# The group norm behind a recurrent scan: its variance summed over whole rows, root and reciprocal taken on whole tiles

## The diff under test

The variance is now summed by the matmul with `headones` over the whole rows of squares, as the mean is, so the sum stands on every partition of its head. ScalarE takes the root of two PSUM tiles of 128x512 into `sq_n`, VectorE the reciprocal of both halves there, and the product with `y` follows in the same step. The columns, the spreading copy and the transposes go, and the norm has five steps for six.

```diff
@@ -3638,7 +3638,7 @@
     over_i = lambda x: x.rearrange("p (c i) -> p c i", c=NC)
     quarter = lambda g: y_wkv[:, :, g * 256:(g + 1) * 256]
     gn_spread = mem.sq_n[:].rearrange("p n t -> p (n t)")
-    GN_STEPS, GAP = 6, 4
+    GN_STEPS, GAP = 5, 4
     BEFORE_SCAN = GAP + NPAIR + 1
 
     def recurrence(ends, scan, norm):
@@ -3734,20 +3734,11 @@
                     t.matmul(ps[:], headones[:], quarter(g)[:, 2 * m:2 * m + 2, :], start=True, stop=True).then_inc(
                         *So.T.up("mean", g, m))
             if j == 2:
-                ps = tile_of(t, "two", "var", g)
-                t.wait_ge(*A.of("sq", g))
-                for n in range(8):
-                    last = t.matmul(ps[:, 2 * n:2 * n + 2], mem.sq_n[:, n // 2, n % 2 * P:(n % 2 + 1) * P], headsel,
-                                    start=True, stop=True)
-                last.then_inc(*So.T.up("var", g))
-            if j == 4:
                 for m in range(2):
-                    ps = tile_of(t, "two", "gn", g, m)
-                    t.wait_ge(*So.V.of("col", g))
-                    for i in range(4):
-                        last = t.transpose(ps[:, i * P:(i + 1) * P], gn_spread[:, (4 * m + i) * P:(4 * m + i + 1) * P],
-                                           ident[:])
-                    last.then_inc(*So.T.up("gn", g, m))
+                    ps = tile_of(t, "two", "var", g, m)
+                    t.wait_ge(*A.of("sq", g))
+                    t.matmul(ps[:], headones[:], mem.sq_n[:, 2 * m:2 * m + 2, :], start=True, stop=True).then_inc(
+                        *So.T.up("var", g, m))
 
         yield from recurrence(ends, scan, norm)
 
@@ -3772,13 +3763,15 @@
             if j == 1:
                 s.wait_ge(*So.V.of("centre", g, 1))
                 if g:
-                    s.wait_ge(*So.T.of("gn", g - 1, 1))
+                    s.wait_ge(*So.V.of("scaled", g - 1, 1))
                 s.activation(mem.sq_n[:], quarter(g), ACT.Square).then_inc(*So.A.up("sq", g))
             if j == 2:
-                s.wait_ge(*So.T.of("var", g))
-                s.activation(mem.gn_col[:], psum.tile("var", g)[:, 0:16], ACT.Sqrt, bias=gn_eps_col,
-                             scale=1.0 / 64).then_inc(*So.A.up("std", g))
-                psum.drained(So.A, "var", g)
+                for m in range(2):
+                    s.wait_ge(*So.T.of("var", g, m))
+                    s.activation(mem.sq_n[:, 2 * m:2 * m + 2, :],
+                                 psum.tile("var", g, m)[:].rearrange("p (n t) -> p n t", n=2), ACT.Sqrt,
+                                 bias=gn_eps_col, scale=1.0 / 64).then_inc(*So.A.up("std", g, m))
+                    psum.drained(So.A, "var", g, m)
 
         yield from recurrence(ends, idle, norm)
 
@@ -3837,17 +3830,13 @@
                         *So.V.up("centre", g, m))
                     psum.drained(So.V, "mean", g, m)
             if j == 3:
-                v.wait_ge(*So.A.of("std", g))
-                v.reciprocal(mem.gn_col[:], mem.gn_col[:]).then_inc(*So.V.up())
-                v.wait_ge(*So.V.last())
-                v.tensor_copy(spread_out(gn_spread), by_heads(mem.gn_col)).then_inc(*So.V.up("col", g))
+                for m, ym in halves_:
+                    std = mem.sq_n[:, 2 * m:2 * m + 2, :]
+                    v.wait_ge(*So.A.of("std", g, m))
+                    v.reciprocal(std, std).then_inc(*So.V.up())
+                    v.wait_ge(*So.V.last())
+                    tt(v, ym, ym, std, ALU.mult).then_inc(*So.V.up("scaled", g, m))
             if j == 4:
-                v.wait_ge(*So.A.of("sq", g))
-                for m, ym in halves_:
-                    v.wait_ge(*So.T.of("gn", g, m))
-                    tt(v, ym, ym, two(psum.tile("gn", g, m)), ALU.mult).then_inc(*So.V.up("scaled", g, m))
-                    psum.drained(So.V, "gn", g, m)
-            if j == 5:
                 v.wait_ge(*So.V.of("scaled", g, 1))
                 for p in range(NPAIR):
                     ts(v, y[:, p, :], y[:, p, :], vec["ln_x_w_2"][:, p:p + 1], vec["ln_x_b_2"][:, p:p + 1], ALU.mult,
```

## The program it belongs to

```python
y = wkv7_scan(r, decay, k, v, -kk, kk * a)
mean = jnp.mean(y, axis=-1, keepdims=True)
var = jnp.mean(jnp.square(y - mean), axis=-1, keepdims=True)
y = ((y - mean) * lax.rsqrt(var + GN_EPS)).reshape(B, S, RWKV_DIM)
y = y * ln_x_w.astype(f32) + ln_x_b.astype(f32)
...
y = (y + bonus.reshape(B, S, RWKV_DIM)).astype(z.dtype) * g
```

## Where the time went without the edit

| what | value |
|---|---|
| median of 3 runs | 2709.16 us (2704.68 to 2712.22) |
| the profiled execution, its time and its span | 2704.42 us, 2702.6 us |
| TensorE matmuls (PE), busy over the span | 2623.6 us, 97% |
| VectorE (DVE), busy over the span | 1797.1 us, 66% |
| ScalarE (ACT), busy over the span | 983.2 us, 36% |
| PE share of the chain that ended last | 83% |
| 1602 to 1610 us: PE / DVE / ACT busy | 7.60 / 2.92 / 4.45 us |
| 1610 to 1616 us: PE / DVE / ACT busy | 5.72 / 5.00 / 2.13 us |
| 1616 to 1630 us: PE / DVE / ACT busy | 12.36 / 9.93 / 3.50 us |

### Profiler output for the unedited kernel

The page is one execution under the profiler, slowest core; times in us unless marked ns, Lnnn a source line. Parts: engine busy times, 40 slices in busy tenths (PEclk is TensorE's granted clock), DMA queues, the critical chain, the costliest instruction groups (busy, mean ns, idle before and its releaser), DMA issues.

```text
span 2702.6 us, 37725 instructions
## 1 busy us (share of the span) xinstructions
PE 2623.6 (97%) x15032; PEld 2126.6 (79%) x15032; DVE 1797.1 (66%) x2308; ACT 983.2 (36%) x1344; POOL 434.4 (16%) x393
## 2 busy tenths in 40 slices
PE   7989999999999999999999999999999999999998
PEld 5777888888888888877777677678888888888876
DVE  7895776777667565446554765744698887765554
ACT  5353443333333421024444533422342323333422
POOL 2001122222200000000144312103112221000211
PEclk8999999999999999999999999999999999999999
DMA  5332223232498523245557534144234348986401
GB/s 196 51 114 101 78 87 113 98 113 102 149 340 290 173 94 119 78 138 161 167 159 219 121 126 142 48 152 144 94 113 168 141 159 295 336 313 211 153 26 63
DMA packets 303021, 401.93 MB, mean 149 GB/s; under 512 B 66336, under 2 KB 180896, under 8 KB 300800
## 3 DMA queue, kind: packets, MB, share of 16 engines
q1 hardware_dynamic: 302848, 399.53, 43.9%
HBM read 278.51 MB, written 121.21 MB: 148 GB/s over the span
## 4 chain that ended last, share of the span: by engine, by line
PE 83%; DVE 6%; issue 2%; ACT 2%; DMA 1%; SPq 0%; DVEq 0%; ACTq 0%
PE bank L939 8%; PE bank L940 8%; PE bank L942 8%; PE bank L2025 6%; PE bank L2026 6%; PE bank L2027 6%; PE bank L916 6%; PE bank L918 6%; PE bank L917 6%; PE bank L3422 2%; PE bank L2646 2%; PE bank L2647 1%; PE bank L2648 1%; PE bank L3452 1%; PE bank L3711 1%
## 5 line engine op out<-in xcount | busy, mean ns | idle before, releaser
L939 PE MATMUL bank<-hi,hi 128*128 128x512 f32 x1008 | 392.9, 390 | 2.1 <-ACT kept L2081 1.4
L183 DVE TENSOR_TENSOR w_lo<-w_raw,w_hi 128x2048 fp32r<-128x2048 f32 (+4 forms) x123 | 257.5, 2107 | 139.0 <-ACT w_hi L482 84.3
L2025 PE MATMUL bank<-w_hi,w_hi 128*128 128x512 f32 x756 | 294.3, 389 | 1.0 <-DVE w_lo L183 1.0
L2026 PE MATMUL bank<-w_lo,w_hi 128*128 128x512 f32 x756 | 294.1, 389 | 0.0
L2027 PE MATMUL bank<-w_hi,w_lo 128*128 128x512 f32 x756 | 294.1, 389 | 0.0
L916 PE MATMUL bank<-op_hi,w_hi 128*128 128x512 f32 x608 | 238.2, 392 | 0.1
L918 PE MATMUL bank<-op_hi,w_lo 128*128 128x512 f32 x608 | 237.1, 390 | 0.0
L917 PE MATMUL bank<-op_lo,w_hi 128*128 128x512 f32 x608 | 237.0, 390 | 0.0
L183 POOL TENSOR_TENSOR sq_sum<-sq_sum,sq 128x1024 f32<-128x1024 f32 (+1 forms) x33 | 70.5, 2136 | 988.9 <-ACT sq L759 987.4
L940 PE MATMUL bank<-block_lo,hi 128*128 128x512 f32 x576 | 224.1, 389 | 0.0
L942 PE MATMUL bank<-hi,block_lo 128*128 128x512 f32 x576 | 224.1, 389 | 0.0
(11 more groups left out here) (524 smaller groups left out, 5511.5 us busy)
## 6 DMA issues: line engine op xcount, KB each, us to landing
f_scratch<-f_out SPq DMA_DIRECT2D x189, 256.0 KB, 2.0
w_raw<-f_scratch SPq DMA_DIRECT2D x42, 1024.0 KB, 9.5
w_raw<-in_w_ffn_down SPq DMA_DIRECT2D x28, 1024.0 KB, 5.6
record<-record_scratch SPq DMA_DIRECT2D x16, 1024.0 KB, 5.2
block<-in_w_ffn_up SPq DMA_DIRECT2D x16, 1024.0 KB, 5.4
w_raw<-in_w_down SPq DMA_DIRECT2D x14, 1024.0 KB, 5.5
w_raw<-in_w_in SPq DMA_DIRECT2D x13, 1024.0 KB, 6.0
block<-in_w_gate SPq DMA_DIRECT2D x11, 1024.0 KB, 5.3
```

The lines of the kernel that those rows point to most:

```text
L183: return e.tensor_tensor(out, x, y, op)
L939: t.matmul(ps[:], w.hi(q, n)[:, j, :], x.hi(i, n)[:, j, :], start=start, stop=False, skip_group_check=more)
L2025: t.matmul(ps[:], ws[0][:, j, wc], xs[0][:, j, :], start=start, stop=False, skip_group_check=more)
L2026: t.matmul(ps[:], ws[0][:, j, wc], xs[1][:, j, :], start=False, stop=False, skip_group_check=more)
```

## Timing with the edit

The kernel now needs 0.96% more time.

| kernel | median of 3 runs | profiled execution, time and span |
|---|---|---|
| before | 2709.16 us (2704.68 to 2712.22) | 2704.42 us, 2702.6 us |
| after | 2732.66 us (2731.53 to 2735.78) | 2732.66 us, 2730.9 us |

The change makes the kernel slower by 23.5 us: ratio 1.0096, 95% interval 1.008 to 1.0112.

What follows compares the result with a forecast made beforehand. TensorE was taken to bound the attention stage, waiting on VectorE's copy behind two wide reciprocals. TensorE 5.6 us later, less a little given back, was taken as 5 us a quarter: 2709 + 4 x 5 = 2729 us, range 2717 to 2740.

Steps and rivals of the forecast that it cites:

- The reciprocal's price: On VectorE in the norm: 512 elements a partition estimated at 3.0 to 3.6 us, two in one step.
- The wait: First quarter's scan matmuls: VectorE held about 7 us longer before the copy of us, TensorE some 5.6 us later.
- The fourth quarter: Attention stage: the forecast took 5 us in each of four quarters, 4 x 5 = 20 us.
- The sum: Whole kernel: 5 us a quarter, 4 x 5 = 20 us, so 2709 + 20 = 2729 us.
- What the later step gives back: Later norm step: products leaving it give a little back, since TensorE had short waits there; no separate size.
- The saving on TensorE: Attention stage: transposes' 5.0 us go, whole-row variance matmuls 7.8 us for 7.9, saving some 1.2 us a quarter.
- The other side: VectorE's wide reciprocal takes 0.7 us for 512, VectorE isn't held: 2704 us; faster by over 0.3% given chance 0.05.
- wider roots: On ScalarE in the norm: the two wider roots fall into its idle time; no cost given.

## Afterwards

### Why the prediction was right

The forecast was slower, 2729 us between 2717 and 2740. Measured were 2732.66 us against 2709.16.

- **The main cause.** It is the reciprocal's length on VectorE. The 512 elements a partition took 3.35 us, twice in one step of the norm and in each of four quarters, ahead of what TensorE's next matmul needs. With a copy of 0.42 us in the reciprocal's place, and all else of the change left in, the kernel took 2702.7 us against 2707.1 for the kernel before beside it. With two such reciprocals added to the kernel before and nothing else changed, it took 2738.1.
- **The reciprocal's price.** Worked out from the rows of 16 and 32 elements, it was 3.0 to 3.6 us. It measured 3.35 us, 6.25 ns an element and 4.8 times the product of the same shape (3346 for 692 ns). The Trainium skill, "VectorE: DVE Perf Modes", section "First, the fixed hardware budget", says that the reciprocal is an iterative division with a repeat count of 8. The trace agrees as far as it is slow for each element, 6.25 ns; no run here shows the count.
- **The wait.** VectorE was to be held about 7 us longer, and TensorE to stand 5.6 us later at the scan matmul of the first quarter that needs the copy `us`. That step took VectorE 8.1 us (1615.39 to 1623.45) for 0.9, so 7.1 us longer, and TensorE waited 7.56 us. Counted from the norm's first matmul, the scan matmul came 1626.30 - 1603.72 - (1615.11 - 1597.20) = 4.7 us later. Over the four quarters, TensorE's idle time grew by 22.9 us.
- **The fourth quarter.** The forecast took this wait of the scan four times. It came three times (7.56, 7.04 and 7.42 us): in the last quarter no scan is left. There TensorE waited 7.62 us for the attention's output, which VectorE also wrote behind the reciprocals. The forecast had not named this wait; that it was as long was luck.
- **The sum.** The forecast took four times 5 us; measured were 23.1 us in the norm's stretch, or 5.8 a quarter. Two errors of the sum partly cancel. The reciprocals, set against copies in their place, brought 23.0 us of idle time, and the rest of the change, with those copies, took 5.7 us off the stretch: 17.3 us or 4.3 a quarter, less than the 5 taken. The rest, 5.8 us over the four quarters, is slower matmuls, for which the sum had no price. After the wait of 7.56 us the granted clock was 0.57 between 1626.3 and 1633.0 us, most of it at the lower of its two levels, 1.2 for 2.4 GHz, and four score matmuls took 2.93 us for 1.56. The Trainium skill, "TensorE: Matmul & The Clock Gate", section "Part 1: The HAM clock gate", says that the clock is set by how busy TensorE has lately been and is halved when it has idled. The trace agrees here: it fell behind a wait of 7.56 us. Over the stretch, the same matmuls took 132.7 us at a granted clock of 0.90 with the reciprocals, and 126.9 us at 0.98 with the copies. So the direction and the range rest on the right mechanism, but that 2729 lies within 4 us of the measured time is partly luck.
- **What the later step gives back.** The forecast counted on a little from the products that leave it. The two waits for `xs`, 3.0 us in the kernel before, are gone in the kernel after; that the moved products are the reason wasn't tested.
- **The saving on TensorE.** The forecast was 1.2 us a quarter, about 5 in all. The transposes' 5.0 us were saved, and the whole-row matmuls cost what the narrow ones had (7.9 us). Without the reciprocals the saving shows: with copies in their place the kernel was 4.4 us faster than before. With them it is paid back to the clock.
- **The other side.** The strongest case against the forecast was a wide reciprocal at 0.7 us for 512 elements, which would have given 2704 us. It failed at that first condition: the reciprocal took 3.35 us. The kernel with a copy of 0.42 us in its place, at 2702.7 us, shows that the time would have come out near there.
- **ScalarE.** Its wider roots were to fall into idle time. They took 0.68 us each, and with them in and the reciprocals out, TensorE's idle time was the 10.9 us of before.

### What to carry to other kernels

An operation that is slow for each element, as the reciprocal is here, belongs on the compact form of the data: 16 elements a partition in each quarter cost 0.25 us, the spread form 6.7. The steps that seem roundabout (columns, a spreading copy, transposes) were what paid for that, and the saving on the busiest engine, 5 us here, was to be set against the longest single hold on an engine that it waits for, 8.1 us a quarter, not against that engine's busy share of 66%. Where slow work can't be avoided in an interleaved program, cutting it into pieces over several steps can help: the same division in four steps of the norm cost 10.0 us over the kernel before, and 23.5 us in one step, with a little more work on VectorE. The rest was not absorbed: TensorE still idled 24.3 us in the norm's stretch, for 10.9 before.

### What was not expected of the hardware

The loss by the clock did not grow with the delay. One reciprocal a quarter made the matmuls of the norm's stretch 6.4 us slower than a copy in its place (granted clock 0.92 for 0.98), and two no slower than one (5.8 us, 0.90). Added to the kernel before, two made them 10.0 us slower (0.88 for 0.96). Each figure is from one profiled execution.

In the kernel before, the narrow variance matmuls, 16 records with two columns each, were followed at once or within 1 us by slower matmuls in three of four quarters. In the first, 16 value matmuls behind them took 1.76 us; behind the whole-row form they took 1.09. The granted clock was 0.54 from 1606.2 to 1609.9 us of the kernel before, and 1.00 from 1612.8 to 1615.0 us of the kernel after. Behind the whole-row form this was seen in no quarter of the kernel after, of the two with copies in place of one or both reciprocals, or of the one with the division cut over four steps. But with the two wide reciprocals added to the kernel before, only the first quarter showed it so soon, and the third 1.3 us later. So the rows don't settle what brought the clock down there.
